# Differential attention in a two-layer encoder: weighting and subtracting the two softmax maps on VectorE, before the transposes and the value product

### What does this kernel compute?

```python
def one_block(q_blk):                      # blocks of 128 queries
    s = jnp.einsum('bqhcd,bkhcd->bhcqk', q_blk, k, preferred_element_type=jnp.float32) * scale
    p = jax.nn.softmax(s, axis=-1)
    a = (p[:, :, 0] - lam * p[:, :, 1]).astype(v.dtype)
    return jnp.einsum('bhqk,bkhv->bqhv', a, v)
```

### Which lines change?

For the differential branch alone (`diff=True`) VectorE scales the second exponential map by -lambda/sum and adds the first one scaled by 1/sum; the result, 128x256, goes to `A_maps`, two slots in a part of `kT` that this branch does not use. TensorE transposes this one map (two blocks) and makes one value product of it; VectorE then only copies the 128x64 result. The transposes come two steps after the scores (`lag = 2`), not one, and the value product three steps after, not two; the loop has 19 steps instead of 18. A new semaphore, `s_mixed`, tells TensorE that a map is there and ScalarE that a slot of `Pr` is free again. The 12 projection units are dealt out over the 19 steps.

```diff
+        A_maps = kT[:, 4:6, :]
 # ScalarE
-            def attention(n, fill=(), units=0):
+            def attention(n, fill=(), units=0, diff=False):
-                for s in range(n + 2):
+                lag = 2 if diff else 1
+                for s in range(n + 1 + lag):
                     if s < n:
                         u = c.sc
                         act.wait_ge(s_max, u + 1)
-                        if s >= 2:
+                        if s >= 2 and diff:
+                            act.wait_ge(s_mixed, c.mixed + s - 1)
+                        elif s >= 2:
                             act.wait_ge(s_pt, pt_of[s - 2] + 1)
...
-                    if 1 <= s <= n:
-                        pt_of[s - 1] = c.pt
-                        v = (first + s - 1) % 2
-                        pt_copy(PT[:, v, :], bank=2)
+                    if lag <= s < n + lag:
+                        pt_of[s - lag] = c.pt
+                        v = (first + s - lag) % 2
+                        pt_copy(PT[:, v, 0:256] if diff else PT[:, v, :], bank=2)
 # VectorE
                         if diff:
-                            link(V.tensor_tensor(rsum[:, u % 4, 1:2], rsum[:, u % 4, 1:2], nlam[:, :], ALU.mult))
-                    if s >= 2:
-                        u = u0 + s - 2
+                            if s >= 3:
+                                dve.wait_ge(s_pt, c.pt + s - 2)
+                            mix = A_maps[:, u % 2, :]
+                            link(V.tensor_scalar(mix, Pr[:, u % 2, 256:512], rsum[:, u % 4, 1:2], nlam[:, :],
+                                                 ALU.mult, ALU.mult))
+                            V.scalar_tensor_tensor(mix, Pr[:, u % 2, 0:256], rsum[:, u % 4, 0:1], mix, ALU.mult,
+                                                   ALU.add).then_inc(s_mixed, 1)
+                    if s >= 1 + lag:
+                        u = u0 + s - 1 - lag
                         c.pv += 1
                         dve.wait_ge(s_pv, c.pv)
...
                         if diff:
-                            link(V.tensor_scalar(dst, ps[:, 3, hd:2 * hd], rsum[:, u % 4, 1:2], None, ALU.mult))
-                            V.scalar_tensor_tensor(dst, ps[:, 3, 0:hd], rsum[:, u % 4, 0:1], dst, ALU.mult,
-                                                   ALU.add).then_inc(s_pv_free, 1)
+                            V.tensor_copy(dst, ps[:, 3, 0:hd]).then_inc(s_pv_free, 1)
 # TensorE
+                lag = 2 if diff else 1
+                maps = 1 if diff else 2
...
-                    if 1 <= s <= n:
-                        u = u0 + s - 1
-                        pe.wait_ge(s_p, u + 1)
+                    if lag <= s < n + lag:
+                        u = u0 + s - lag
+                        if diff:
+                            c.mixed += 1
+                            pe.wait_ge(s_mixed, c.mixed)
+                            src = A_maps[:, u % 2, :]
+                        else:
+                            pe.wait_ge(s_p, u + 1)
+                            src = Pr[:, u % 2, :]
                         pe.wait_ge(s_pt_copied, c.pt)
-                        for m in range(4):
-                            ins = T.transpose(ps[:, 2, P * m:P * m + P], Pr[:, u % 2, P * m:P * m + P], ident[:, :])
+                        for m in range(2 * maps):
+                            ins = T.transpose(ps[:, 2, P * m:P * m + P], src[:, P * m:P * m + P], ident[:, :])
...
-                    if s >= 2:
-                        u = u0 + s - 2
-                        pe.wait_ge(s_pt_copied, copied[s - 2])
-                        if s >= 3:
+                    if s >= 1 + lag:
+                        v = s - 1 - lag
+                        u = u0 + v
+                        pe.wait_ge(s_pt_copied, copied[v])
+                        if v >= 1:
                             pe.wait_ge(s_pv_free, c.pv)
-                        for hh in range(2):
+                        for hh in range(maps):
                             for kt in range(2):
                                 ins = T.matmul(ps[:, 3, hd * hh:hd * hh + hd],
                                                PT[:, u % 2, 256 * hh + P * kt:256 * hh + P * kt + P],
-                                               values(s - 2, hh, kt), start=kt == 0, stop=kt == 1)
+                                               values(v, hh, kt), start=kt == 0, stop=kt == 1)
```

More of the change, by code:

```diff
@@ L85, in __init__ @@
         self.pv = 0
+        self.mixed = 0
         self.gates = 0
@@ L217, in build @@
         s_p = sem("probs_ready")
+        s_mixed = sem("diff_map_ready")
         s_outT = sem("branch_outputs_lo_ready")
@@ L588, in attention @@
                         c.sc += 1
-                    if 1 <= s <= n:
-                        pt_of[s - 1] = c.pt
-                        v = (first + s - 1) % 2
-                        pt_copy(PT[:, v, :], bank=2)
-                    share(fill, units, s, n + 2)
+                    if lag <= s < n + lag:
+                        pt_of[s - lag] = c.pt
+                        v = (first + s - lag) % 2
+                        pt_copy(PT[:, v, 0:256] if diff else PT[:, v, :], bank=2)
+                    share(fill, units, s, n + 1 + lag)
+                if diff:
+                    c.mixed += n
             def squares(parts, ready, between=None):
@@ L791, in _ @@
                 others = gated()
-                attention(16, others, 12)
+                attention(16, others, 12, diff=True)
                 run(others)
@@ L1087, in attention @@
                         if diff:
-                            link(V.tensor_tensor(rsum[:, u % 4, 1:2], rsum[:, u % 4, 1:2], nlam[:, :], ALU.mult))
-                    if s >= 2:
-                        u = u0 + s - 2
+                            if s >= 3:
[7 more added lines that the diff above has]
+                        u = u0 + s - 1 - lag
                         c.pv += 1
                         dve.wait_ge(s_pv, c.pv)
-                        dst = out(s - 2)
+                        dst = out(s - 1 - lag)
                         if diff:
-                            link(V.tensor_scalar(dst, ps[:, 3, hd:2 * hd], rsum[:, u % 4, 1:2], None, ALU.mult))
-                            V.scalar_tensor_tensor(dst, ps[:, 3, 0:hd], rsum[:, u % 4, 0:1], dst, ALU.mult,
-                                                   ALU.add).then_inc(s_pv_free, 1)
+                            V.tensor_copy(dst, ps[:, 3, 0:hd]).then_inc(s_pv_free, 1)
                         else:
@@ L1564, in plain_T, with attention @@
                     c.pt += 1
-            def attention(n, scores, values, hd, fill=(), units=0):
+            def attention(n, scores, values, hd, fill=(), units=0, diff=False):
                 u0 = c.sc
                 copied = {}
-                for s in range(n + 2):
+                lag = 2 if diff else 1
+                maps = 1 if diff else 2
+                for s in range(n + 1 + lag):
                     if s < n:
@@ L1584, in attention @@
                         ins.then_inc(s_sc, 1)
-                    share(fill, units, s, n + 2)
-                    if 1 <= s <= n:
-                        u = u0 + s - 1
-                        pe.wait_ge(s_p, u + 1)
+                    share(fill, units, s, n + 1 + lag)
+                    if lag <= s < n + lag:
+                        u = u0 + s - lag
+                        if diff:
+                            c.mixed += 1
[4 more added lines that the diff above has]
+                            src = Pr[:, u % 2, :]
                         pe.wait_ge(s_pt_copied, c.pt)
-                        for m in range(4):
-                            ins = T.transpose(ps[:, 2, P * m:P * m + P], Pr[:, u % 2, P * m:P * m + P], ident[:, :])
+                        for m in range(2 * maps):
+                            ins = T.transpose(ps[:, 2, P * m:P * m + P], src[:, P * m:P * m + P], ident[:, :])
                         ins.then_inc(s_pt, 1)
                         c.pt += 1
-                        copied[s - 1] = c.pt
-                    if s >= 2:
-                        u = u0 + s - 2
-                        pe.wait_ge(s_pt_copied, copied[s - 2])
-                        if s >= 3:
+                        copied[s - lag] = c.pt
+                    if s >= 1 + lag:
[3 more added lines that the diff above has]
+                        if v >= 1:
                             pe.wait_ge(s_pv_free, c.pv)
-                        for hh in range(2):
+                        for hh in range(maps):
                             for kt in range(2):
@@ L1749, in diff_values @@
                     return Z[:, kt, c0:c0 + DV]
-                attention(16, diff_scores, diff_values, DV, gated(), 12)
+                attention(16, diff_scores, diff_values, DV, gated(), 12, diff=True)
                 gates = gated()
```

### What does the profiler show before the change?

How to read it: one execution, slowest core, us unless ns; L and a number is a source line. 1 busy time by engine, 2 the same in 40 slices (tenths; PEclk the granted TensorE clock), 3 DMA queues, 4 the chain that set the end, 5 groups by cost and what they waited for, 6 DMA issues and landing times.

```text
span 2031.2 us, 26738 instructions
## 1 busy us (share of the span) xinstructions
PE 1879.3 (93%) x8702; PEld 1513.9 (75%) x8702; DVE 1379.7 (68%) x1748; ACT 1112.8 (55%) x1636; POOL 153.8 (8%) x183
## 2 busy tenths in 40 slices
PE   5899998887999789999978869999999999999997
PEld 4687776776788677777767667877777777777775
DVE  4644555555455656455556458888888888888887
ACT  3444454343444444544434347777777777777775
POOL 2070003011000104300111010000000000000000
PEclk8999999988999989999988969999999999999999
DMA  8444424333555354434244229999999999999994
GB/s 287 157 135 136 159 90 134 125 125 101 189 187 186 124 192 145 146 124 146 82 147 156 73 76 357 326 357 325 355 327 354 327 354 328 355 327 355 328 354 163
DMA packets 302167, 442.26 MB, mean 218 GB/s; under 512 B 15216, under 2 KB 226032, under 8 KB 302096
## 3 DMA queue, kind: packets, MB, share of 16 engines
q1 hardware_dynamic: 294960, 422.63, 61.5%
q0 software_dynamic: 5392, 18.42, 3.1%
q10 hardware_dynamic: 1744, 0.27, 0.1%
HBM read 436.02 MB, written 5.24 MB: 217 GB/s over the span
## 4 chain that ended last, share of the span: by engine, by line
PE 87%; DVE 6%; ACT 3%; POOL 2%; DMA 1%; issue 1%; DVEq 0%; SPq 0%; ACTq 0%; POOLq 0%
PE ps L1482 26%; PE ps L1484 24%; PE ps L1483 24%; PE ps L1582 3%; PE ps L1602 3%; PE ps L1591 2%; PE ps L1829 2%; PE ps L1626 1%; DMA raw<-in_w_in_dram 1%; DVE w_lo L273 1%; PE ps L1549 1%; ACT w_hi L268 1%; PE ps L1840 1%; DVE E L1120 1%; PE ps L1562 1%
## 5 line engine op out<-in xcount | busy, mean ns | idle before, releaser
L273 DVE TENSOR_TENSOR w_lo<-raw,w_hi 128x1024 fp32r<-128x1024 f32 (+2 forms) x806 | 953.0, 1222 | 263.9 <-ACT w_hi L268 255.4
L268 ACT ACTIVATE w_hi<-raw 128x1024 fp32r<-128x1024 f32 (+2 forms) x806 | 806.9, 1047 | 299.0 <-PE ps L1484 287.9
L1482 PE MATMUL ps<-w_hi,oT_hi 128*128 128x512 f32 (+1 forms) x968 | 400.4, 414 | 20.5 <-DVE oT_lo L905 6.3
L1484 PE MATMUL ps<-w_hi,oT_lo 128*128 128x512 f32 (+1 forms) x968 | 384.2, 397 | 0.0
L1483 PE MATMUL ps<-w_lo,oT_hi 128*128 128x512 f32 (+1 forms) x968 | 382.8, 395 | 0.0
L1482 PE MATMUL ps<-w_hi,hT_hi 128*128 128x512 f32 (+1 forms) x752 | 305.4, 406 | 34.8 <-DVE w_lo L273 12.6
L1484 PE MATMUL ps<-w_hi,hT_lo 128*128 128x512 f32 (+1 forms) x752 | 299.6, 398 | 0.0
L1483 PE MATMUL ps<-w_lo,hT_hi 128*128 128x512 f32 (+1 forms) x752 | 299.4, 398 | 0.0
L1482 PEld LDWEIGHTS ps<-w_hi,oT_hi 128*128 128x128 f32 x968 | 185.6, 192 | 75.4 <-DVE w_lo L273 10.7
L1484 PEld LDWEIGHTS ps<-w_hi,oT_lo 128*128 128x128 f32 x968 | 185.4, 191 | 41.7
L1483 PEld LDWEIGHTS ps<-w_lo,oT_hi 128*128 128x128 f32 x968 | 186.4, 193 | 33.4
(11 more groups left out here) (209 smaller groups left out, 1641.5 us busy)
## 6 DMA issues: line engine op xcount, KB each, us to landing
raw<-in_moe_w_gate_dram SPq DMA_DIRECT2D x176, 512.0 KB, 4.9
raw<-in_moe_w_up_dram SPq DMA_DIRECT2D x176, 512.0 KB, 6.2
raw<-in_moe_w_down_dram SPq DMA_DIRECT2D x176, 512.0 KB, 4.7
raw<-in_w_in_dram SPq DMA_DIRECT2D x72, 512.0 KB, 4.6
raw<-in_mem_wkv_dram SPq DMA_DIRECT2D x32, 512.0 KB, 5.1
raw<-in_w_branch_dram SPq DMA_DIRECT2D x24, 512.0 KB, 4.6
raw<-in_w_in_dram SPq DMA_DIRECT2D x24, 480.0 KB, 6.9
raw<-in_dense_w_gate_dram SPq DMA_DIRECT2D x22, 512.0 KB, 4.0
```

The lines of the kernel that those rows point to most:

```text
L268: nc.scalar.activation(w_hi[:, hi_slot(us), 0:w], raw_of(us), ACT.Copy).then_inc(s_hi, 1)
L273: nc.vector.tensor_tensor(w_lo[:, hi_slot(us), 0:w], raw_of(us), w_hi[:, hi_slot(us), 0:w].bitcast(f32), ALU.subtract).then_inc(s_lo, 1)
L1482: T.matmul(out, a_hi, b_hi, start=start, stop=False)
L1484: return T.matmul(out, a_lo, b_hi, start=False, stop=stop)
```

### What were the times without the change?

| what | value |
|---|---|
| time, median of 3 runs | 2029.61 us (2020.08 to 2029.85) |
| span of the profiled execution | 2031.2 us |
| TensorE matmul (PE) busy | 1879.3 us, 93% of the span |
| TensorE weight load (PEld) busy | 1513.9 us, 75% |
| VectorE (DVE) busy | 1379.7 us, 68% |
| ScalarE (ACT) busy | 1112.8 us, 55% |
| GpSimd (POOL) busy | 153.8 us, 8% |
| mean granted TensorE clock | 0.963 of full speed |
| differential attention, first layer | 253.8 to 331.2 us |
| differential attention, second layer | 933.0 to 1010.4 us |

### What did the forecast say?

TensorE was taken to bound the differential attention. Removing 0.64 us a step, 20.5 us in all, and adding 2 us of new waits gave 2029.6 - 20.5 + 2 = about 2011 us, range 2004 to 2022 us 8 times in 10.

### What happened to the run time?

Change in run time: -1.2%.

The changed kernel took 2000.65 us (median; 1998.67 to 2003.80), beside 2027.17 us for the kernel before: ratio 0.9875, 95% interval 0.9847 to 0.9904. One run of the kernel before, of 4756.32 us, was in a slow state and stands in none of the ratios and ranges. The profiled execution took 2003.80 us, its span is 2002.0 us.

What follows compares the result with a forecast made beforehand.

Steps and rivals of the forecast that it cites:

- TensorE bounds the differential attention: In each of two layers' differential attention, TensorE is busy for 75.87 of 77.40 us, above VectorE (42.43) and ScalarE (38.96).
- Half of the transposes and products: Each of 16 steps per layer loses 0.22 us of transposes and 0.42 us of value products, 20.5 us in all.
- VectorE's new work: In the differential attention, two 0.42 us passes and a copy add about 6 us a layer, staying under TensorE's time.
- the strongest way to the other side: Each step waits 1.0 us for the whole mix, saving 0.64: 11.5 us more, 2041 us; slower by over 0.5%: chance 0.04.
- New waits around the gate evictions: In the differential attention, small new waits around the gate evictions cost about 1 us a layer.
- The end of the stage keeps its chain: The differential attention's end still runs through the last value product, VectorE and GpSimd; no gain was counted.
- The time starts from 2029.6 us: The whole kernel before the change was put at 2029.6 us, from which the gain was subtracted.

### Why was the prediction right on the cause and its range missed?

The forecast was 2011 us, with a range of 2004 to 2022 us; the measured median was 2000.65 us, below the range.

The main cause of the result is that TensorE has less to do in the stage that it bounds, the differential attention of a layer (called the stage here). In each of 32 steps the transposes and the value products fell from 1.28 to 0.61 us, and the stage from 77.40 to 66.70 us where the clock was granted in full in both. With this TensorE work put back, and all else as changed, the kernel took 2027.91 us, 1.0010 times the kernel before (0.9992 to 1.0029), so that by the interval at most 1.6 us of the gain can come from the rest of the change.

- TensorE bounds the differential attention. Right: its matmuls were busy for 75.87 of 77.40 us before, and for 64.98 of 66.70 us after.
- Half of the transposes and products is 0.64 us a step, 20.5 us in all. Right in kind and nearly in size: 0.67 us a step, 21.4 us in all. The product's half brought 0.45 us and not 0.42 us, because the four products that are left take 0.39 us, less than half of 0.84. With the second product alone put back the time was 12.4 us over the changed kernel by its ratio.
- VectorE's new work, 0.42 us a pass, stays hidden. Right: the passes over 128x256 took 0.412 and 0.484 us, VectorE had 47.86 us of work in a stage where 48 were forecast, and TensorE's weight load waited for a combined map once in 16 steps, for 0.8 us. So the strongest way to the other side, a wait for the whole mix in each step, did not come about. The 0.159 us in its price are those of an operation that the change removes; the reciprocal that does stand ahead of the two passes takes about as long, 0.154 us, so that the price itself is not far off.
- New waits around the gate evictions cost 1 us a layer. This step failed: TensorE stood still for 1.53 us in a stage before and 1.72 us after, 0.2 us a layer and not 1. Its wait for a gate eviction by VectorE did grow, from 0.2 to 0.7 us, and its wait for ScalarE's copy of the transposed map from 0.4 to 0.6 us; but its wait for VectorE to take a value product away fell from 0.9 to 0.4 us. Of the 2 us that were taken off the gain, 1.6 should have stayed.
- The end of the stage keeps its chain through the last value product, VectorE and GpSimd. Right, but no gain was put down for it: from the end of the last value product on the chain to GpSimd's start 4.10 us became 3.26 us, 0.84 us a layer, as VectorE has one copy to do where it had two operations. This lies within the 10.7 us of a layer. In return, of the 10.7 us that TensorE's shorter steps add up to, 9.84 us shortened the stage up to that product.
- The time starts from 2029.6 us, and the range may end at 2004 us. This step failed, and it is the larger one. Over more runs the kernel before has a median of 2024.93 us, and one and the same program lies anywhere from 2014.61 to 2032.25 us; 2029.6 us was near the top. 2024.9 - 21.4 = 2003.5 us would have been the middle, and the runs of the changed kernel, 1997.49 to 2005.23 us, lie about it. The three times that were there, 2020.08 to 2029.85 us, showed little more than half of that scatter, and the range took no account of it.

Of the 10.4 us between the forecast and the median, then, 4.7 us are the start and 2.9 us the gain, put at 18.5 us net in place of the 21.4 us by which the two stages are shorter at the full clock. The other 2.8 us are scatter: six more runs of the changed kernel had a median of 2004.24 us, just inside the range, so that on which side of its end the median fell was luck.

In the traces the scatter is the granted clock's. In the first pair of them the kernel lost 29.2 us of span, which looks like more than the removed work; but outside the two stages, where nothing was changed, that pair differs by 14.3 us, and two traces of the unchanged kernel differ there by 15.0 us (1876.4 and 1861.4 us). TensorE's matmul time there, for the same program, differs by about as much, 1727.5 and 1712.0 us. Inside the stages the changed kernel's first trace lost 3.2 and 3.3 us to stretches in which a projection matmul advanced every 0.43 us in place of 0.23. Of the timed runs of the kernel before those at a mean granted clock of 0.963 took 2029 to 2030 us, the one at 0.974 took 2014.61 us; but those at 0.966 lie anywhere from 2023.41 to 2032.25 us, so that the mean clock does not account for all of their scatter.

The Trainium skill, page "TensorE: Matmul & The Clock Gate", in its part on the HAM clock gate, says of the warm-up that the number of slow matmuls of one and the same kernel varies from run to run. The traces here show such a difference over whole executions: two of the kernel before had mean granted clocks of 0.963 and 0.970, and spans of 2031.2 and 2019.4 us. The same page names 1.2 and 2.4 GHz as the two levels; the 0.43 and 0.23 us between projection matmuls are near that ratio of two.

What stays open: which run gets its stretches at the low clock level where. No run here set that on purpose, so that the 15 us outside the stages are shown to come without any change, but what places them is not shown. Nor is it shown whether the change itself draws such stretches into its stage: three of four traced stages of the changed kernel had them, and one of four of the kernel before. Each of the four lost 3.2 or 3.3 us by them, and what they cost is in the measured times already.

### What carries over to other kernels?

Where TensorE bounds a stage, combine two products of the same values before them and not after: here VectorE's two passes of 0.41 and 0.48 us over the maps were hidden, since it had 35 us to spare in the stage before, and TensorE had 0.67 us less to do in a step. The map also got one more step of lag, and it came late once in 16 steps; no run shows how it would be without. Look at the end of the stage too, where VectorE's shorter last operations gave 0.84 us a layer. Before a gain of one per cent is read off a single pair of traces, look at how far the parts of the program that the change does not touch have moved, and take the starting point from many runs.

### What did the runs show of the hardware that was not expected?

The clock fell inside a stage in which TensorE was hardly ever idle. In the changed kernel's first trace, with TensorE's matmuls busy for 68.20 of 69.90 us, the projection unit at 305.5 us ran at the low level after 3.5 us of scores, transposes and value products alone (from 302.0 us on, without a pause). The same sequence at 272.8 to 276.3 us left the clock high, as did the whole first stage of its second trace (granted clock 1.00), so that the sequence by itself does not decide it. In the traces of the kernel before and the changed one, each of the eight low stretches within a stage begins either with the first projection unit of the stage or right behind a step without a unit, but most such places stayed at the high level. The four stages in which it fell had two low stretches each and lost 3.2 or 3.3 us.
